# Conditioning tiles moved in front of the gate/up tiles of a two-layer decoder, layers unrolled, weights stored by tile

**Profiler page.** How to read it: one execution, slowest core, us unless ns; L and a number is a source line. 1 busy time by engine, 2 the same in 40 slices (tenths; PEclk the granted TensorE clock), 3 DMA queues, 4 the chain that set the end, 5 groups by cost and what they waited for, 6 DMA issues and landing times.

```text
span 3120.3 us, 57845 instructions
## 1 busy us (share of the span) xinstructions
PE 2733.1 (88%) x21296; PEld 2531.2 (81%) x21296; DVE 1232.2 (39%) x2098; ACT 772.8 (25%) x1076; POOL 159.5 (5%) x299
## 2 busy tenths in 40 slices
PE   5999897987879579999979997979797796799997
PEld 4999796975656569999969996969676566699997
DVE  3333124365633543332153331244646345533312
ACT  2333023220012233322233320232201122333221
POOL 0000001001330000000000000010113200000000
PEclk8999798975555689999969997989655557899998
DMA  6222623212453112222342226233124531122231
GB/s 201 87 87 87 184 87 93 77 41 59 115 168 102 41 53 87 86 87 73 89 142 87 87 87 185 87 89 79 50 59 120 162 92 48 50 86 87 72 92 67
DMA packets 524671, 291.40 MB, mean 93 GB/s; under 512 B 20545, under 2 KB 518882, under 8 KB 524162
## 3 DMA queue, kind: packets, MB, share of 16 engines
q1 hardware_dynamic: 513154, 266.58, 29.3%
q0 software_dynamic: 11392, 23.23, 2.6%
HBM read 285.98 MB, written 3.77 MB: 93 GB/s over the span
## 4 chain that ended last, share of the span: by engine, by line
PE 81%; DVE 6%; issue 4%; DMA 3%; SPq 3%; ACT 2%; DVEq 0%; ACTq 0%; POOL 0%; POOLq 0%
PE ps L610 61%; PE ps L731 5%; PE ps L729 3%; DMA sb_wslot<-w_ada 3%; PE ps L621 2%; PE ps L778 2%; PE ps L805 2%; PE ps L630 1%; PE ps L593 1%; PE ps L788 1%; SPq L458 1%; DVE sb_x L1202 1%; ACT sb_h L907 1%; SPq L456 1%; PE ps L751 1%
## 5 line engine op out<-in xcount | busy, mean ns | idle before, releaser
L610 PE MATMUL ps<-sb_h_lo,sb_w_hi 128*128 128x272 f32 x3360 | 697.2, 289 | 0.0
L917 ACT ACTIVATE sb_w_hi<-sb_wslot 128x1024 fp32r<-128x1024 f32 (+2 forms) x322 | 333.0, 1037 | 1444.8 <-PE ps L610 1310.9
L1153 DVE TENSOR_TENSOR sb_w_lo_ffn<-sb_wslot,sb_w_hi 128x1024 fp32r<-128x1024 f32 (+1 forms) x272 | 324.3, 1195 | 776.5 <-ACT sb_w_hi L917 776.0
L610 PE MATMUL ps<-sb_h_hi,sb_w_hi 128*128 128x272 f32 x2816 | 585.7, 289 | 31.2 <-DVE sb_h_lo L1180 31.2
L610 PE MATMUL ps<-sb_h_hi,sb_w_lo_ffn 128*128 128x272 f32 x2816 | 585.3, 289 | 0.0
L610 PEld LDWEIGHTS ps<-sb_h_lo,sb_w_hi 128*128 128x128 f32 x3360 | 531.8, 190 | 0.0
L610 PEld LDWEIGHTS ps<-sb_h_hi,sb_w_hi 128*128 128x128 f32 x2816 | 445.7, 189 | 32.3 <-issue 32.3
L610 PEld LDWEIGHTS ps<-sb_h_hi,sb_w_lo_ffn 128*128 128x128 f32 x2816 | 442.3, 190 | 0.0
L610 PE MATMUL ps<-sb_act_hi,sb_w_hi 128*128 128x272 f32 x1408 | 294.2, 290 | 11.1 <-DVE sb_w_lo_ffn L1153 11.1
L610 PE MATMUL ps<-sb_act_lo,sb_w_hi 128*128 128x272 f32 x1408 | 293.1, 289 | 0.0
L610 PE MATMUL ps<-sb_act_hi,sb_w_lo_ffn 128*128 128x272 f32 x1408 | 292.8, 289 | 0.0
(11 more groups left out here) (245 smaller groups left out, 3046.7 us busy)
## 6 DMA issues: line engine op xcount, KB each, us to landing
sb_wslot<-ffn_w_gu SPq DMA_DIRECT2D x176, 512.0 KB, 3.7
sb_wslot<-w_ada SPq DMA_DIRECT2D x144, 512.0 KB, 5.1
sb_wslot<-ffn_w_down SPq DMA_DIRECT2D x64, 512.0 KB, 3.8
sb_wslot<-w_in SPq DMA_DIRECT2D x32, 512.0 KB, 3.8
sb_wslot<-ffn_w_down SPq DMA_DIRECT2D x32, 384.0 KB, 3.3
sb_down<-key_pages POOLq DMA_DIRECT2D x128, 96.0 KB, 2.2
sb_down<-key_pages SPq DMA_DIRECT2D x128, 96.0 KB, 2.0
sb_wslot<-w_out SPq DMA_DIRECT2D x16, 512.0 KB, 4.0
```

The costliest lines, as they stand in the source:

```text
L610: last = mm(ps[:, 2 * pair + b, 0:TH], weights, moving[:, kc, b * TH:(b + 1) * TH], start=first, stop=final)
L917: act_fn(w_hi[s][:, 0:rows, 0:cols], wslot[i][:, 0:rows, 0:cols], ACT.Copy).then_inc(w_hi_done.sem, 1)
L1153: v.tensor_tensor(w_lo[s][:, 0:rows, 0:cols], wslot[i][:, 0:rows, 0:cols], w_hi[s][:, 0:rows, 0:cols].bitcast(F32), ALU.subtract).then_inc ...
```

**Old kernel.**

| | before |
|---|---|
| median of the runs | 3120.13 us |
| the profiled execution | 3122.29 us, span 3120.3 us |
| granted TensorE clock, mean | 0.826 |
| TensorE products | 2733.1 us busy, 88% |
| VectorE | 1232.2 us busy, 39% |
| ScalarE | 772.8 us busy, 25% |
| chain that ended last | TensorE 81%, VectorE 6%, DMA 3% |
| conditioning products (L621) | 144.0 us busy, 99.1 us idle before them |
| DMA packets | 524671, of which 518882 under 2 KB; 291.40 MB |

**Computes.**

```
D_MODEL, D_FF, DEPTH, N_MOD = 1024, 2816, 2, 9
def swiglu(h, w_gu, w_dn):
    g, u = jnp.split(h @ w_gu, 2, axis=-1)
    return (jax.nn.silu(g) * u) @ w_dn
def layer_forward(x, c, pos, lw, conv_buf, h0, attn_fn):
    mod = (c @ w_ada_l + b_ada_l).reshape(c.shape[0], N_MOD, -1)
    sh1, sc1, gt1, sh2, sc2, gt2, sh3, sc3, gt3 = [mod[:, m][:, None, :] for m in range(N_MOD)]
    f = swiglu(rms_norm(x, g[0]) * (1 + sc1) + sh1, w_gu[0], w_dn[0])
    x = x + 0.5 * gt1 * rms_norm(f, g[1])
    h = rms_norm(x, g[2]) * (1 + sc2) + sh2
    xl, gl, q, k, v, qi, ki, wi = project(h, w_in_l, pos)
    ...  # conv and RG-LRU give y_lru; top-k attention over prompt or paged cache gives y_att
    y = jnp.concatenate([y_lru, y_att], axis=-1) @ w_o
    x = x + gt2 * rms_norm(y, g[3])
    f = swiglu(rms_norm(x, g[4]) * (1 + sc3) + sh3, w_gu[1], w_dn[1])
    x = x + 0.5 * gt3 * rms_norm(f, g[5])
```

**Modification.** The layers are unrolled in the program. Three conditioning groups of the first layer come first (`EARLY`); every other group is worked on in gate/up, one conditioning tile in front of each of eight gate/up tiles: five groups in the first FFN of each layer, one in the second FFN, and there also the three groups with which the next layer begins. In such a round two slots of the ring hold gate/up tiles and two conditioning tiles. Gate tiles alternate between two bank pairs, up tiles all take a third one, and banks 6 and 7 take the conditioning products and their transposes. The attention loop and the gap between gate/up and down lose their conditioning work. On the host, weights are laid out so that each partition's part of a tile is contiguous, and the bias of the conditioning is a tile of its own, loaded once.

```
+class Mixed(Phase):
+    def __init__(self, groups, first):
+        self.rounds, self.per_round, self.slots, self.first, self.is_ada = groups, 2 * RING, 2, first, False
...
+    def raw(self, u, n):
+        return n % 2 * 2, u * RING + n // 2
+    def chunk(self, u, m):
+        return m % 2 * 2 + 1, u * RING + m // 2
+class Layer:
+    def __init__(self, l):
+        self.gu1 = Mixed(5, l * NMOD + EARLY), Phase(U_GU - 10, RING, RING)
...
+        groups = 1 + EARLY if l + 1 < DEPTH else 1
+        self.gu2 = Mixed(groups, l * NMOD + 8), Phase(U_GU - 2 * groups, RING, RING)
...
 # loads
-                    with sp.Fori(0, U_GU) as u:
+                    with sp.Fori(0, mixed.rounds) as u:
+                        for n in range(2 * RING):
+                            chunk(mixed, u, n)
+                            piece(mixed, u, n, tile_of(gu, u * RING + (n // 2 + n % 2 * FC)))
+                    with sp.Fori(0, plain.rounds) as u:
...
 # TensorE
+                def gate_or_up(ph, u, n, k):
+                    if n % 2 == 0:
+                        pe.wait_ge(act_ready.sem, act_ready.at(l, k + 1 - 2))
+                    else:
+                        pe.wait_ge(act_raw.sem, act_raw.at(l, k))
+                    piece(ph, u, n, 2 if n % 2 else n // 2 % 2, w_lo_ffn, h_hi, h_lo, ...)
+                with pe.Fori(0, mixed.rounds) as u:
+                    for n in range(2 * RING):
+                        if n % RING == 0:
+                            pe.wait_ge(modT_ready.sem, modT_ready.at(0, u * 2 + (mixed.first * 2 + n // RING)))
+                        i, k = mixed.chunk(u, n)
+                        ada_chunk(i, k + (mixed.full0[i] + 1), n, 6)
+                        gate_or_up(mixed, u, n, u * RING + (f * FC + n // 2))
+                    pe.wait_ge(ada_read.sem, ada_read.at(0, u + mixed.first))
+                    ada_transposes(u + mixed.first, 7)
+                with pe.Fori(0, plain.rounds) as u:
...
-                    ada_chunk(l, ADA2, i * RPF, hd, 0)      # in the attention loop
 # VectorE, in gate/up
+                        for i in range(ph.per_round // 2):
...
+                            v.tensor_tensor(act_lo[...], tsil[:, i % 2, :], act_hi[...], ALU.subtract).then_inc(act_ready.sem, 1)
+                            if ph is mixed and i % 2 == 1:
+                                half = i // 2
+                                slot, _ = ph.chunk(0, RING - 1)
+                                ada_half(u + ph.first, half, slot, u * RING + (2 * half + 2 + ph.ada0[slot]), 6)
+                        if ph is mixed:
+                            ada_bias(u + ph.first, u + (ph.first - l * NMOD), 7)
...
-                ffn_operands(0, GU1, DN1, lambda: ada(ADA1, 2, 5))
+                ffn_operands(0, ph.gu1, ph.dn1)
...
 # host
+def in_tiles(w, cols=P):
+    *lead, k, n = w.shape
+    w = w.reshape(*lead, k // P, P, n // cols, cols)
+    w = np.moveaxis(w, -2, len(lead))
+    return np.ascontiguousarray(np.swapaxes(w, -3, -2)).reshape(*lead, n // cols, P, k // P * cols)
```

More of the change, by code:

```diff
@@ L72 @@
 TQ = T // 4
[L74 to L75 removed]
+V_G, V_CW, V_CB, V_BA, V_BX, V_LAM = 0, 48, 64, 68, 72, 76
+V_ALL = 80
 ST_H, ST_C, ST_ALL = 0, LC * NSEQ, LC * NSEQ * 4
@@ L83 @@
 DN_K = (8, 8, 6)
+EARLY = 3
 class Phase:
@@ L95, in __init__, with start, add @@
     def __init__(self, rounds, per_round, slots, is_ada=False, tail=0):
-        self.rounds, self.per_round, self.slots, self.tail = rounds, per_round, slots, tail
+        self.rounds, self.per_round, self.slots, self.tail, self.is_ada = rounds, per_round, slots, tail, is_ada
+        self.start()
+        for n in range(rounds * per_round + tail):
+            self.add(n % slots, is_ada)
+    def start(self):
         self.full0, self.ada0, self.split0 = list(Phase.full), list(Phase.ada), list(Phase.split)
         self.used0, self.order0 = list(Phase.used), Phase.order
[L99 to L105, removed]
+    def add(self, slot, is_ada):
+        Phase.full[slot] += 1
+        (Phase.ada if is_ada else Phase.split)[slot] += 1
+        if not is_ada:
+            Phase.used[(Phase.order - self.order0) % 2] += 1
+            Phase.order += 1
     def has(self, u, n):
@@ L117, in part, with has @@
         return n % 2, u * (self.per_round // 2) + n // 2
[L120 to L128, removed]
+class Mixed(Phase):
+    def __init__(self, groups, first):
+        self.rounds, self.per_round, self.slots, self.first, self.is_ada = groups, 2 * RING, 2, first, False
+        self.start()
+        for n in range(groups * self.per_round):
+            self.add(self.chunk(0, n)[0], True)
+            self.add(self.raw(0, n)[0], False)
+    def has(self, u, n):
+        return True
+    def raw(self, u, n):
[5 more added lines that the diff above has]
+        self.gu1 = Mixed(5, l * NMOD + EARLY), Phase(U_GU - 10, RING, RING)
+        self.dn1 = Phase(DC // 2, 2 * len(DN_K), len(DN_K))
+        self.into = Phase(PC // RING, RING, RING, tail=1)
+        self.out = Phase(DC // RING, RING, RING)
+        groups = 1 + EARLY if l + 1 < DEPTH else 1
+        self.gu2 = Mixed(groups, l * NMOD + 8), Phase(U_GU - 2 * groups, RING, RING)
+        self.dn2 = Phase(DC // 2, 2 * len(DN_K), len(DN_K))
+ADA0 = Phase(EARLY * RPF, RING, RING, is_ada=True)
+LAYERS = [Layer(l) for l in range(DEPTH)]
 PAGE_UNROLL = 4
@@ L485, in _, with tile_of, load, chunk @@
             sp.dma_start(pages[:, :], a["page_table"]).then_inc(s_in.sem, 16)
-            sp.wait_ge(s_in.sem, 64)
+            sp.dma_start(bada[:, :], a["b_ada"]).then_inc(s_in.sem, 16)
+            sp.wait_ge(s_in.sem, 80)
             sp.wait_ge(cleared.sem, 1)
[L488 to L493, removed]
+            for l in range(DEPTH):
+                ph = LAYERS[l]
+                def tile_of(ap, m, k0=0, k1=DC, cols=P):
+                    return ap[:, bass.ds(m, 1), :, k0 * cols:k1 * cols].rearrange("a b p (c n) -> p (a b c) n", n=cols)
+                w_in, w_in_last, w_out = (layer_of(a[n], l) for n in ("w_in", "w_in_last", "w_out"))
+                ada = a["w_ada"].rearrange("l m p n -> (l m) p n").unsqueeze(0)
+                def load(i, ada_before, split_before, src):
+                    hold(sp, passed[0], ada_used[i].sem, ada_used[i].at(0, ada_before))
+                    sp.wait_ge(w_split[i].sem, w_split[i].at(0, split_before))
+                    sp.dma_start(wslot[i][:, 0:src.shape[1], 0:src.shape[2]], src).then_inc(w_full[i].sem, 16)
                 def piece(ph, u, n, src):
                     i, k = ph.raw(u, n)
[L498 to L502, removed]
+                    load(i, ph.ada0[i] + (k if ph.is_ada else 0), (0 if ph.is_ada else k) + ph.split0[i], src)
+                def chunk(ph, u, m):
+                    i, k = ph.chunk(u, m)
+                    load(i, k + ph.ada0[i], ph.split0[i], tile_of(ada, u * DC + (ph.first * DC + m)))
                 def pieces(ph, src, first=0, start=0, rounds=None):
@@ L521, in ffn_loads @@
                             m, j = divmod(n, len(DN_K))
-                            k0 = sum(DN_K[:j]) * P
-                            piece(dn_ph, u, n,
-                                  rows(dn[:, k0:k0 + DN_K[j] * P, bass.ds(u * (2 * P) + m * P, P)]))
+                            k0 = sum(DN_K[:j])
+                            piece(dn_ph, u, n, tile_of(dn, u * 2 + m, k0, k0 + DN_K[j]))
                 sp.wait_ge(vec_free.sem, vec_free.at(l, 0))
@@ L539, in _ @@
                                      layer_of(a[name], l)[:, b].rearrange("a i j -> (a i) j")).then_inc(gate_full.sem, 16)
-                pieces(IN, w_in)
-                piece(IN, PC // RING, 0, rows(w_in[:, :, PC * P:IN_COLS]))
+                pieces(ph.into, w_in)
+                piece(ph.into, PC // RING, 0, tile_of(w_in_last, 0, cols=LAST))
                 key_loads(sp, True, l, 0)
@@ L642, in ffn @@
-            def ffn(l, f, gu_ph, dn_ph, between):
-                with pe.Fori(0, U_GU) as u:
-                    for n in range(RING):
[L645 to L652, removed]
+                        i, k = ADA0.raw(g * RPF, m)
@@ new lines, in ada_first, with ffn @@
+                        ada_chunk(i, k + (ADA0.full0[i] + 1), m, m // RING)
+                    pe.wait_ge(ada_read.sem, ada_read.at(0, g))
+                    ada_transposes(g, 2)
+                hold(pe, passed[1], ada_read.sem, ada_read.at(0, EARLY))
+            def ffn(l, f, gu_ph, dn_ph):
+                mixed, plain = gu_ph
+                def gate_or_up(ph, u, n, k):
[3 more added lines that the diff above has]
+                        pe.wait_ge(act_raw.sem, act_raw.at(l, k))
+                    piece(ph, u, n, 2 if n % 2 else n // 2 % 2, w_lo_ffn, h_hi, h_lo,
+                          norm=2 * f if ph is mixed and n == 0 else None)
+                hold(pe, passed[1], xn_ready.sem, xn_ready.at(l, (2 * f + 1) * DC))
+                with pe.Fori(0, mixed.rounds) as u:
[8 more added lines that the diff above has]
```

(169 more changed lines are left out.)

124 lines of the change are left out of this document (48 added, 76 removed).

**Outcome.** Change in run time: +2.3%.

The changed kernel took 3195.81 us (median of 4 runs, 3192.83 to 3199.03) beside 3122.24 us for the kernel before (4 runs): a ratio of 1.0232, 95% interval 1.0219 to 1.0245.

The account below looks back on a forecast made before the run. TensorE was taken to bound the kernel in gate/up, running gapless at full clock. Costs of 231 + 15 less savings of 90, 25 and 105 gave 26 us more, plus 10 for the clock: 3155 us, range 3085 to 3215.

Parts of the forecast that it names:

- The cost of a group inside gate/up without the clock: Inside gate/up, 15 times: 5 us of tiles, 3 us of transposes, two TensorE idles of 3.7 us; 231 us added.
- The allowance for the clock: Inside gate/up, pauses of nearly 4 us may drop the clock at times; 10 us added in all.
- The early group: A third early conditioning group adds 15 us, the spacing of two bias adds.
- What was removed between gate/up and down: Three conditioning groups between gate/up and down go: 45 us per layer, 90 us in all.
- The opening groups of the second layer: The two groups that open the second layer go, saving about 25 us.
- Attention: Tiles, transposes and load waits there total 127 us for both layers; 105 us counted, as VectorE's counting ends some iterations.
- The strongest case that the forecast put against itself: Attention gives back all 127 us and copy waits are 2 us, not 3.7: about 3073 us.

**Why the prediction was right in direction and too small in size.**

The main cause of the outcome: VectorE copies each half group of conditioning products behind the tail of an up product, TensorE needs that copy before its next work, and so it stands still twice in each of the 15 groups inside gate/up, 3.8 and 3.0 us, with the granted clock at half for some 5 us after each. Moving that copy alone to a place where VectorE was idle took the kernel from 3195.81 to 3015.95 us, which is 3.4% under the kernel before, with all the rest of the change in place. The layout of the weights has no visible part: with the weights stored by rows again the changed kernel took 3197.66 us.

- **The cost of a group inside gate/up without the clock** was forecast as 15.4 us: 5 us of tiles, 3 us of transposes and two pauses of 3.7 us. With the pauses filled by products whose results nobody reads, which keeps the clock up, the second FFN of layer 1 with its four groups took 477.4 us, against 416.8 us without groups, so a group cost 15.1 us. That step held as a sum. The pauses measured 3.8 and 3.0 us; the second is shorter because the transposes of the first half run at its beginning. The 8 us for tiles and transposes were partly luck: a group without pauses cost 8.0 us (448.8 us for that FFN with the copy moved), but its 16 transposes took 1.85 us there at full clock, so the tiles cost about 6 us. The 3 us had been read where the granted clock stood at 0.50.
- **The allowance for the clock is the step that failed.** The forecast held that pauses of nearly 4 us "may also drop the clock at times" and added 10 us in all. The clock fell at all 30 pauses, not at times, and a group cost 20.2 us (497.8 us for the same FFN) instead of 15.1: 5.1 us, 15 times, is about 76 us, as much as filling the pauses took off the kernel (3195.81 to 3119.53 us). The trace of the kernel before had a sign of it. Its last up product before the conditioning groups ends at about 331.3 us; TensorE's timeline and the windows there (granted clock is the third column from the end) read

```profile
331.25 1.95 PE L621 MATMUL ps<-sb_wslot,sb_cT 128*32 128x128 f32 x64
336.76 1.08 PE L621 MATMUL ps<-sb_wslot,sb_cT 128*32 128x128 f32 x16 [3.56 <-DMA sb_wslot<-w_ada]
...
326.00:332.00 6.00, 6.00 (x71) 5.85 (x73) 1.37 (x2) 0.05 (x1) 0.00 (x0) 1.00 0.00 0
332.00:338.00 6.00, 2.28 (x60) 1.53 (x52) 1.40 (x3) 0.66 (x1) 0.00 (x0) 0.80 0.78 229
338.00:344.00 6.00, 3.99 (x52) 2.60 (x53) 0.69 (x1) 0.00 (x0) 0.00 (x0) 0.50 0.91 258
```

  so that, behind four conditioning tiles, a single wait of 3.56 us for a load was followed by half clock. This trace alone could not tell the wait from the narrow products ahead of it; filling the pauses did. The Trainium skill, "TensorE: Matmul & The Clock Gate", section "HAM oscillation — how this bites in real kernels", describes a kernel whose TensorE waits in each tile and pays for the fall of the clock in each of them anew. The trace of the changed kernel agrees: the clock fell anew behind each of the 30 pauses, for instance to 0.50 for 5.2 us behind a pause of 3.8 us.
- **The early group** was forecast at 15 us and measured 14.7 (54.4 to 69.1 us at the first norm); in two other runs, whose beginning is the same, it was 11.5 and 11.2.
- **What was removed between gate/up and down** was forecast at 90 us. A first FFN without conditioning would take about as long as the second one, so it was 45.4 and 43.4 us, 89 us in all. The opening groups of the second layer, forecast at 25 us, gave 25.3.
- **Attention** was forecast to give back 105 us of the 127 us that conditioning took there in the trace of the kernel before, since VectorE's counting for the top-k was expected to end some steps. The stages from projection to output gave back 125.3 us. In layer 1, from the in-projection's norm to the end of the top-k, TensorE's busy time went from 424.98 to 379.75 us and its idle time from 69.2 to 50.8 us: nearly all that was taken out was on the path, and no other wait filled it. This error of 20 us went the other way and hid a part of the first one, which was luck. The strongest case that the forecast put against itself, all 127 us from attention and waits of 2 us, thus came true in its first half; the waits measured 3.4 us on average.

The forecast's sum was thus 231 + 10 + 15 - 90 - 25 - 105 = 36 us; the stages give 301 + 15 - 89 - 25 - 125 = 77 us, which is the difference between the profiled executions. The time lay within the range of 3085 to 3215 us, but the slowdown was twice that forecast.

Of the 301 us which the 15 groups cost inside gate/up, about 76 us went to the clock (3195.81 us, and 3119.53 us with the pauses filled) and about 104 us to the pauses (3119.53 us, and 3015.95 us with the copy moved); the rest, some 120 us or 8 us a group, is the work of tiles and transposes itself. In the places that they left, the same groups had cost 89 + 25 - 15 + 125 = 224 us on the path, so the idea is worth about 100 us once TensorE no longer waits: with the copy moved the kernel was 106 us below the kernel before.

**What to carry to other kernels.**

When work is put between the products of an engine that runs without gaps, look at where its results are picked up on the other engine: a copy that stands in program order behind another product's tail makes the busy engine wait for that tail, although its own input was ready a whole product earlier. Price such a pause as the pause plus the slow stretch behind it: here 6.8 us of pauses per group brought 5.1 us more through the clock. Before dropping such a change, move the pick-up into idle time of its engine; here one moved copy turned 2.3% slower into 3.4% faster.

**What the runs showed of the hardware.**

Each of the 30 pauses of 3.0 to 3.8 us between dense products was followed by half clock (0.50 over five microseconds in 28 of them); with the pauses filled and waits of 0.53 and 0.39 us left, the window of 68 us was granted 1.00 throughout. In front of the 3.0 us pauses stand 0.95 us of narrow transposes, so it is not shown that 3.0 us alone suffice.

Pieces of 512 bytes and contiguous ones of 4096 bytes brought weights about equally fast, though with different loads on the DMA engines. These are the windows from 18 to 66 us, where three conditioning groups wait for loads, first of the changed kernel, then with the weights by rows:

```profile
18.00:66.00 48.00, 34.39 (x440) 25.92 (x436) 5.79 (x11) 1.06 (x1) 0.00 (x0) 0.74 0.80 284
```

```profile
18.00:66.00 48.00, 35.34 (x454) 26.54 (x450) 6.30 (x11) 1.06 (x1) 0.00 (x0) 0.74 0.97 287
```

The rate is nearly the same (284 and 287 GB/s), while the share in which the DMA engines were busy is 0.80 and 0.97. The Trainium skill, "DMA: Bandwidth & Descriptors", section "Specifications", gives 512 bytes as the least size for the full rate; these two runs agree in that 512 byte pieces were no slower than the contiguous ones. No run tried smaller pieces for the weights.
